# Gated attention's products in one block with its units, and key bits at other places in VectorE's queue

### What is the reference?

```
cq, ck, cv, c_lr, c_gate, dq, dk, dv, iq, ik, iw = split_cols(h @ w_in, CD_SPLITS)
log_a = jax.nn.log_sigmoid((c_lr @ wa2 + ba).astype(F32)) / GLA_TAU
o_c, s_c = gla_chunked(cq.reshape(gshp) * GLA_DK ** -0.5, ck.reshape(gshp),
                       cv.reshape(n_b, l_len, GLA_HEADS, GLA_DV), log_a.reshape(gshp), s0)
o_c = rmsnorm(o_c, gla_g) * jax.nn.silu(c_gate.astype(F32).reshape(n_b, l_len, GLA_HEADS, GLA_DV))
...
idx, valid = select_keys(indexer_scores(qib, wib, ki), q_pos, topk)
```

### What was edited?

The first block goes. Tiles 1 to 4 become units like the others: 24 products into one of the two banks, kept by ScalarE. In each unit the 16 products with `hi` weights come first, and only the first unit of a tile waits: for `hi` at its start, and for `lo` ahead of the last eight products. VectorE's 13 rounds stand at the head of its queue as before; one more round stands ahead of the sample's outputs, two more ahead of the scaling, and one between the scaling and the gating, so that four instead of eight come after the gates. ScalarE's logarithms of the decays come after it kept the first unit of values. The decays' products move to other PSUM banks.

```
 class Units:
     def features(self, pe, n, u):
...
+        one = lambda w, y, k, i: pe.matmul(ps, w[:, k, j, :], y[:, k, t:t + size], start=k == 0 and i == 0, stop=k == KD - 1 and i == 2)
+        if c == 0:
+            pe.wait_ge(W.hi_made[j], n)
+        for k in range(KD):
+            one(W.parts.hi, x.lo, k, 0)
+            one(W.parts.hi, x.hi, k, 1)
         if c == 0:
             pe.wait_ge(W.lo_made[j], n + 1)
-        if self.made >= 2:
-            pe.wait_ge(self.kept, self.made - 1)
         for k in range(KD):
-            for i, (w, x) in enumerate(passes(W.parts, S.h)):
-                last = pe.matmul(self.ps[:, self.made % 2, 0:size], w[:, k, j, :], x[:, k, t:t + size], start=k == 0 and i == 0, stop=k == KD - 1 and i == 2)
+            last = one(W.parts.lo, x.hi, k, 2)
...
+def gla_between_products(nc, S, mixed, gT, gvS, bT, dv_new, passed, keys):
...
         @block.tensor
         def _(pe):
-            units.features(pe, 5, 0)
-            units.features(pe, 5, 1)
+            for n in (1, 2):
+                for u in range(6):
+                    units.unit(pe, n, u)
+                    if (n, u) in ((1, 2), (1, 5), (2, 2)):
+                        decays.multiply(pe, 2 * (n - 1) + u // 3)
+            for n in (3, 4):
+                for t in range(QT + 1):
+                    units.unit(pe, n, t)
+            units.unit(pe, 5, 0)
+            units.unit(pe, 5, 1)
+            pe.wait_ge(decays.z_ready, 3)
             new.scores(pe)
...
         @block.scalar
         def _(act):
+            for j in range(2):
+                mixed.high(act, 1, j)
+            for n in (1, 2):
+                for u in range(6):
+                    units.keep(act, n, u)
+            units.keep(act, 3, 0)
+            decays.logarithms(act)
+            for n in (3, 4):
+                for t in range(1 if n == 3 else 0, QT + 1):
+                    units.keep(act, n, t)
+            act.wait_ge(decays.v_step, 6)
             new.exponentials(act)
...
         @block.vector
         def _(dve):
-            rounds = iter(range(keys.FIRST, keys.BITS))
+            rounds = iter(range(keys.BITS))
+            keys.start(dve)
+            dve.wait_ge(decays.loaded, 48)
+            for i in range(13):
+                keys.round(dve, next(rounds), passed)
...
             new.masked(dve)
             gla.mix(dve, 0)
+            keys.round(dve, next(rounds), passed)
             new.add_outputs(dve)
...
-            keys.round(dve, next(rounds), late)
+            for i in range(3):
+                keys.round(dve, next(rounds), late)
             for h in range(GLA_H):
                 gates.scale(dve, h)
+            keys.round(dve, next(rounds), late)
             for h in range(GLA_H):
                 gates.gate(dve, h)
             for i in rounds:
```

More of the change, by code:

```diff
@@ L2267 @@
 class KeyThresholds:
-    BITS, FIRST = 32, 13
+    BITS = 32
     GROUPS = (slice(0, 3), slice(3, 7))
@@ L2421, in __init__ @@
         self.wa, self.ba = flat[low_rank, 3 * T:3 * T + 2 * P].rearrange("r (f p) -> r f p", f=2), flat[:, 3 * T + 2 * P:3 * T + 2 * P + 2]
-        self.lrT, self.ps = bT[low_rank, 1, :], S.ps[:, 3072:4096]
+        self.lrT, self.ps = bT[low_rank, 1, :], S.ps[:, 0:1024]
         self.loaded, self.product, self.z_ready, self.a_step, self.v_step = add_sems(nc, "gate_loaded", "gate_product", "gate_z", "gate_log_step", "gate_step")
@@ L2476 @@
 class MixedWeights:
-    FIRST = 4
     AT = (CQ, CQ + 2 * P, CV, CV + 2 * P, DK_ + 2 * P, CG, CG + 2 * P, DV_, DV_ + 2 * P, DQ, DQ + 2 * P, DK_)
-    FILLS = {5: 10, 6: 0, 7: 2, 10: 4, 11: 6, 12: 8}
+    VALUES = (3, 4, 8, 9)
     def __init__(self, nc, S, ctx):
@@ L2494, in high @@
         act.activation(self.W.parts.hi[:, :, j, :], self.W.raw[:, :, j, :], ACT.Copy).then_inc(self.W.hi_made[j], 1)
[L2497 to L2556, removed]
 def token_tile(g, t, line):
@@ L2563, with __init__ @@
 class Units:
-    def __init__(self, nc, S, mixed, dvS, dv_new):
-        self.S, self.mixed, self.dvS, self.dv_new = S, mixed, dvS, dv_new
+    def __init__(self, nc, S, mixed, gT, gvS, dv_new):
+        self.S, self.mixed, self.gvS, self.dv_new = S, mixed, gvS, dv_new
+        self.tiles = {1: gT[:, 0:2], 2: gT[:, 2:4], 5: S.home[:, 10:12], 6: S.home[:, 0:2], 7: S.home[:, 2:4], 10: S.home[:, 4:6], 11: S.home[:, 6:8], 12: S.home[:, 8:10]}
         self.ps = S.ps[:, 3072:4096].rearrange("p (b c) -> p b c", b=2)
@@ L2572, in __init__, with bank @@
         self.made = self.saved = 0
+    def bank(self, pe):
+        if self.made >= 2:
+            pe.wait_ge(self.kept, self.made - 1)
+        self.made += 1
+        return self.ps[:, (self.made - 1) % 2]
     def features(self, pe, n, u):
-        (j, c), W, S = divmod(u, 3), self.mixed.W, self.S
+        (j, c), W, x = divmod(u, 3), self.mixed.W, self.S.h
         at, t, size = PIECES[c]
+        ps = self.bank(pe)[:, 0:size]
+        one = lambda w, y, k, i: pe.matmul(ps, w[:, k, j, :], y[:, k, t:t + size], start=k == 0 and i == 0, stop=k == KD - 1 and i == 2)
[4 more added lines that the diff above has]
+            one(W.parts.hi, x.hi, k, 1)
         if c == 0:
             pe.wait_ge(W.lo_made[j], n + 1)
-        if self.made >= 2:
-            pe.wait_ge(self.kept, self.made - 1)
         for k in range(KD):
-            for i, (w, x) in enumerate(passes(W.parts, S.h)):
-                last = pe.matmul(self.ps[:, self.made % 2, 0:size], w[:, k, j, :], x[:, k, t:t + size], start=k == 0 and i == 0, stop=k == KD - 1 and i == 2)
+            last = one(W.parts.lo, x.hi, k, 2)
         last.then_inc(self.done, 1)
-        self.made += 1
     def values(self, pe, n, t):
-        W, S = self.mixed.W, self.S
-        rows = P if t < QT else TS
+        W, x = self.mixed.W, self.S.h
+        ps = self.bank(pe)[0:P if t < QT else TS, 0:GW]
+        one = lambda y, w, k, i: pe.matmul(ps, token_tile(0, t, y[:, k, :]), w[:, k].rearrange("p j c -> p (j c)"), start=k == 0 and i == 0, stop=k == KD - 1 and i == 2)
+        if t == 0:
+            for j in range(2):
+                pe.wait_ge(W.hi_made[j], n)
+        for k in range(KD):
+            one(x.lo, W.parts.hi, k, 0)
+            one(x.hi, W.parts.hi, k, 1)
         if t == 0:
@@ L2593, in values, with unit, keep @@
                 pe.wait_ge(W.lo_made[j], n + 1)
-        pe.wait_ge(self.kept, self.made - 1)
         for k in range(KD):
-            for i, (x, w) in enumerate(passes(S.h, W.parts)):
-                last = pe.matmul(self.ps[0:rows, self.made % 2, 0:GW], token_tile(0, t, x[:, k, :]), w[:, k].rearrange("p j c -> p (j c)"),
-                                 start=k == 0 and i == 0, stop=k == KD - 1 and i == 2)
+            last = one(x.hi, W.parts.lo, k, 2)
         last.then_inc(self.done, 1)
[L2600 to L2604, removed]
-        act.wait_ge(self.done, self.saved + 1)
-        act.activation(self.S.home[:, self.mixed.FILLS[n] + j, t:t + size], self.ps[:, self.saved % 2, 0:size], ACT.Copy).then_inc(self.kept, 1)
-        self.saved += 1
[L2608 to L2617, removed]
+    def unit(self, pe, n, u):
+        if n in self.mixed.VALUES:
+            self.values(pe, n, u)
+        else:
+            self.features(pe, n, u)
+    def keep(self, act, n, u):
+        act.wait_ge(self.done, self.saved + 1)
+        if n in self.mixed.VALUES:
+            rows, g = P if u < QT else TS, self.mixed.VALUES.index(n) % 2
+            line = self.gvS[:, u, :] if u < QT or n < 5 else self.dv_new
+            dst, size, spent = line[0:rows, g * GW:(g + 1) * GW], GW, (0, 1) if u == QT else ()
+        else:
+            j, c = divmod(u, 3)
+            rows, (at, t, size) = P, PIECES[c]
+            dst, spent = self.tiles[n][:, j, t:t + size], (j,) if c == 2 else ()
+        act.activation(dst, self.ps[0:rows, self.saved % 2, 0:size], ACT.Copy).then_inc(self.kept, 1)
+        self.saved += 1
+        if n < len(self.mixed.AT):
+            for j in spent:
                 self.mixed.high(act, n + 1, j)
@@ L2923, in gate @@
         dve.tensor_tensor(self.cg[:, h, :], self.cg[:, h, :], self.gT[:, h, :], ALU.mult).then_inc(self.gated, 1)
-BESIDE = (((6, 1), (6, 2)), ((6, 3), (6, 4)), ((6, 5), (7, 0)), ((7, 1), (7, 2)), ((7, 3), (7, 4)), ((7, 5),), ((8, 0), (8, 1), (8, 2)), ((8, 3), (8, 4)))
-KEPT_GATES = 18
-def gla_beside_products(nc, S, mixed, gT, gvS, bT, dv_new, passed, keys):
+def gla_between_products(nc, S, mixed, gT, gvS, bT, dv_new, passed, keys):
+    CHUNKS = (((6, 1), (6, 2)), ((6, 3), (6, 4)), ((6, 5), (7, 0)), ((7, 1), (7, 2)), ((7, 3), (7, 4)), ((7, 5),), ((8, 0), (8, 1), (8, 2)), ((8, 3), (8, 4)))
+    UNITS_OF_GATES = 6 + 6 + 9 + 9 + 6 + 6 + 6
     with ExitStack() as ctx:
+        decays = Decays(nc, S, bT)
         new = GlaSample(nc, S, Carved(S.home[:, 0:4, :]), gT, bT, gvS)
@@ L2938, in gla_beside_products @@
         gates = GlaGates(nc, S, Carved(S.home[:, 4:10, :]), gT, S.home, bT)
-        units = Units(nc, S, mixed, gvS, dv_new)
```

(91 more changed lines are left out.)

### Where does the old version spend its time?

How to read it: one execution, slowest core, us unless ns; L and a number is a source line. 1 busy time by engine, 2 the same in 40 slices (tenths; PEclk the granted TensorE clock), 3 DMA queues, 4 the chain that set the end, 5 groups by cost and what they waited for, 6 DMA issues and landing times. The chain is left out here.

```text
span 3296.5 us, 47753 instructions
## 1 busy us (share of the span) xinstructions
PE 3047.3 (92%) x19749; PEld 2807.1 (85%) x19749; DVE 1536.5 (47%) x2251; ACT 920.8 (28%) x1456; POOL 153.2 (5%) x106
## 2 busy tenths in 40 slices
PE   8999789799999999997689998699889999999999
PEld 7998777599999999996488888355479999999998
DVE  4299444543322323342694869554243332342332
ACT  3155245442211111122222431464123220110110
POOL 0021100000000000000011121001100000000000
PEclk8999889899999999998698989899789999999999
DMA  5438146211111111112111010414531111111111
GB/s 157 122 126 280 47 137 192 88 55 45 45 45 45 46 43 51 42 41 83 40 39 53 14 39 15 138 56 156 173 104 45 45 45 45 45 42 48 45 47 69
DMA packets 277414, 246.50 MB, mean 75 GB/s; under 512 B 29112, under 2 KB 252281, under 8 KB 275201
## 3 DMA queue, kind: packets, MB, share of 16 engines
q1 hardware_dynamic: 263388, 198.94, 19.9%
q10 hardware_dynamic: 9894, 32.66, 2.9%
q0 software_dynamic: 4000, 13.11, 1.1%
HBM read 216.09 MB, written 62.44 MB: 84 GB/s over the span
## 5 line engine op out<-in xcount | busy, mean ns | idle before, releaser
L236 PE MATMUL ps<-h_given,w_parts_given 128*128 128x352 f32 x6048 | 979.8, 323 | 0.0
L236 PEld LDWEIGHTS ps<-h_given,w_parts_given 128*128 128x128 f32 x6048 | 979.0, 188 | 0.0
L236 PE MATMUL ps<-hidden_ffn,w_parts_given 128*128 128x352 f32 x4176 | 685.5, 326 | 21.0 <-DVE w_parts_given L212 21.0
L236 PEld LDWEIGHTS ps<-hidden_ffn,w_parts_given 128*128 128x128 f32 x4176 | 683.6, 190 | 22.0 <-issue 22.0
L212 DVE TENSOR_TENSOR w_parts_given<-w_given,w_parts_given 128x1024 fp32r<-128x1024 f32 (+2 forms) x154 | 181.8, 1181 | 625.7 <-ACT w_parts_given L208 625.7
L208 ACT ACTIVATE w_parts_given<-w_given 128x1024 fp32r<-128x1024 f32 (+2 forms) x154 | 157.9, 1026 | 915.8 <-PE ps L236 871.7
L1841 DVE TENSOR_TENSOR home<-home,ps 128x1056 f32<-128x1056 f32 (+1 forms) x64 | 80.3, 1254 | 432.5 <-PE ps L236 408.5
L2584 PE MATMUL ps<-h_given,w_parts_cd 128*128 128x352 f32 x864 | 151.2, 338 | 10.3 <-PEq L2499 6.4
L2584 PEld LDWEIGHTS ps<-h_given,w_parts_cd 128*128 128x128 f32 x864 | 148.0, 200 | 11.3 <-issue 7.2
L733 DVE SCALAR_TENSOR_TENSOR yT<-uT,taps,yT 128x1024 f32<-128x1024 f32 x120 | 152.8, 1274 | 0.0
L236 PE MATMUL ps<-h,w_parts_ab 128*128 128x352 f32 x720 | 124.0, 334 | 13.6 <-DVE h L583 9.2
(11 more groups left out here) (435 smaller groups left out, 3523.7 us busy)
## 6 DMA issues: line engine op xcount, KB each, us to landing
w_given<-in_w_ffn_gate SPq DMA_DIRECT2D x44, 512.0 KB, 3.8
w_given<-in_w_ffn_up SPq DMA_DIRECT2D x44, 512.0 KB, 3.8
kv_early<-in_cache_dsa_kv SPq DMA_DIRECT2D x60, 256.0 KB, 3.4
w_given<-in_w_ffn_down SPq DMA_DIRECT2D x32, 448.0 KB, 3.8
w_ab<-in_w_in_ab SPq DMA_DIRECT2D x26, 512.0 KB, 4.3
w_cd<-in_w_in_cd SPq DMA_DIRECT2D x24, 512.0 KB, 3.9
x_spill<-home SPq DMA_DIRECT2D x2, 4224.0 KB, 13.5
home<-x_spill SPq DMA_DIRECT2D x2, 4224.0 KB
```

The costliest lines, as they stand in the source:

```text
L236: last = pe.matmul(S.ps[:, j * 1536 + at:j * 1536 + at + size], w[:, k, j, :], x[:, k, t:t + size], start=k == 0 and n == 0, stop=k == kt ...
```

### How fast was the old version?

| what | us |
|---|---|
| median of the runs | 3290.39 |
| the profiled execution's own time; its span | 3298.15; 3296.5 |
| TensorE busy, share of the span | 3047.3, 92% |
| VectorE busy, share of the span | 1536.5, 47% |
| ScalarE busy, share of the span | 920.8, 28% |
| from 1634 to 1690 us: TensorE busy, VectorE busy | 52.97, 56.00 of 56 |
| from 1690 to 1760 us: TensorE busy, VectorE busy | 56.07, 49.91 of 70 |
| from 1760 to 1900 us: TensorE busy, VectorE busy | 133.66, 102.65 of 140 |
| from 1900 to 2045 us: TensorE busy, VectorE busy | 136.74, 118.97 of 145 |
| from 2045 to 2064 us: TensorE busy, VectorE busy | 0.15, 17.36 of 19 |

### What happened to the run time?

Faster: a run takes 0.93% less time than it did.

The changed kernel took 3254.91 us (median of 4 runs, 3253.0 to 3256.62), the kernel before 3287.91 us beside it (median of 4 runs): 33 us less, ratio 0.9907 with a 95% interval of 0.9889 to 0.9926.

The account below looks back on a forecast made before the run. TensorE was taken as the bound where the change acts, with VectorE ending the second block. TensorE's chain 14 us plus the end wait's 15 us gave about 29 us off 3290.4: 3262 us, range 3250 to 3276.

Parts of the forecast that it names:

- moving rounds takes the wait away: End of the second block: the next block's first product waits 3 to 4 us instead of 18.88, 15 us saved.
- The joints: Between weight tiles: 16 products without low parts hide about 2 us before values, 2.4 before features; some 11 us with entry.
- the removed border: Between the two merged blocks: about 5 of the 6.43 us wait saved, only ScalarE's keep and rounding remaining.
- all of TensorE's idle time between 1634 and 2045 us: Where the change acts: TensorE is the bound, and its little idle time is waits for weights between tiles.
- The logarithms' price: Behind the first unit of values: ScalarE's logarithms leave TensorE without kept banks for about 2 us, a loss.
- The finer order of tiles 1 and 2: Units 1 and 2, formerly the first block: their finer order costs about 1 us.
- the 13 to 15 us for TensorE's chain: Through the block to TensorE's last unit: ends about 13 to 15 us earlier, after taking back 3 us.
- the clock just as a danger: Way to slower: added rounds and logarithms stall TensorE over 30 us, its clock falls, about 3305 us; slower 0.02.
- VectorE's end: End of the block's masks: some 43 us earlier, near 2018, before TensorE's 2031.
- The rounds: VectorE's key bits after the gates: four of eight, 7.5 us each, move into waits; tail about 30 us shorter.
- The slack that the forecast saw: At the block's end: VectorE done near 2018, ahead of TensorE's 2031.

### Why was the prediction right, and where its sum was off?

Main cause: TensorE's chain through the gated attention's products, from the block's start (VectorE's first step of the key search there) to TensorE's last unit, became 18.6 us shorter, and VectorE's tail of key bits and masks shrank along with it, so that the norms behind the block wait 3.42 us for it instead of 18.88. The norms' first product comes 34.0 us earlier. Each half was shown alone. With four key rounds moved to places ahead of the last gating and nothing else the kernel took 3269.98 us against 3287.15; with the new block and products and the rounds left where they were it took 3275.1; with both, 3254.91.

- **VectorE ends the block before, and moving rounds takes the wait away.** Forecast: 15 us. Measured: 15.5 us between the traces of before and after, and 15.4 us with the rounds moved alone, where TensorE's last unit stayed at 419.1 us after the block's start. Right.
- **Neither half pays fully without the other.** With the rounds moved alone VectorE's last mask came 25.8 us earlier, and 15.4 us of it reached the norms, as TensorE then ended the block. With the rounds put back into their old places in the changed kernel TensorE's last unit came 19.4 us earlier than before, at 399.7 us, but the norms waited 22.99 us for VectorE, and 15.2 us reached them; by the medians the kernel gained some 12 us. It gained that much because VectorE's rounds behind the gates began 324.0 us after the block's start instead of 337.2.
- **The joints, where TensorE passes from one weight tile to the next.** The forecast was about 2 us less waiting where a tile of values follows, 2.4 where features follow and at the entry, some 11 us in all, and 5 us at the removed border. It held. Ahead of the values (tiles 3, 4 and 9) 4.61 us became 1.92, 5.92 became 4.14 and 4.41 became 2.37; ahead of the features of tile 10 3.83 became 1.50, at the entry 9.70 became 6.85, and at the border 6.43 became 1.50. Together 16.6 us. The prediction took all of TensorE's idle time between 1634 and 2045 us for waits for weights; that reading was not quite right, as TensorE also waited 4.63 us for VectorE ahead of the last chunk of the recurrence, and still does (4.64).
- **The logarithms' price.** Forecast 2 us, measured 2.51 us; as the two banks were full, TensorE waited until ScalarE kept the next unit.
- **The finer order of tiles 1 and 2.** Forecast a loss of 1 us. It cost nothing: 53.0 us before and 52.8 after. This term was wrong, if small.
- **The step that was off: the 13 to 15 us for TensorE's chain.** It came out at 18.6 us. The forecast counted waits only, and thought of the clock just as a danger. But in the first 7 us of tiles 3, 4, 5, 9 and 10 the kernel before had a granted clock of 0.76, 0.64, 0.66, 0.78 and 0.57, behind gaps of 3.8 to 6.4 us, and so ran in part or nearly all the time at the lower of its two levels (1.2 of 2.4 GHz); behind the new gaps of 1.5 to 2.5 us at these places it ran at 1.00. That gives back 2.8 us in tiles 10 to 12, 2.2 in the first two units of tile 5, 1.1 in tile 9, 2.0 in tile 4 and 1.0 in tile 3 (each less its own waits), 9.1 us in all. Against it stand about 4.8 us lost from there to tile 8, which the forecast had not counted (tile 5's start to tile 8's start took 143.3 us instead of 140.6, although its first two units were 2.2 us shorter). With a unit moved ahead of the chunks (128 tokens each), TensorE came to the second chunk's scores before VectorE had mixed them, and waited 2.54 us instead of 0.85, with slower products behind it. The wait was 2.54 us in all four traces with the new block, also where no round was added ahead of the sample's outputs, and 0.85 us in both traces with the old one, also where that round was added; so the added round is not its cause. And 64 small products of the sample took 9.48 us instead of 7.80; that the change did this is not shown, as they took 6.57 us in the same block with the rounds put back. 16.6 + 9.1 - 2.5 - 4.8 us, and 0.2 us in tiles 1 and 2, make the 18.6 us measured. The two terms that the forecast lacked are of opposite sign, and it was luck that they made up for each other in part.
- **The clock is the cause of those 9 us, and not the new order of products.** With the wait for the low part put back at each tile's start, order and block unchanged, the kernel took 3273.25 us. Its six joints grew by 13.9 us, but TensorE's chain by 23.2 us, and at the same five places the clock was 0.61, 0.58, 0.76, 0.78 and 0.56. When 22 products that nothing reads filled the gap ahead of tile 10, the clock there stayed at 1.00 and tiles 10 to 12 took 69.40 us instead of 72.20. The rule of the Trainium skill, page "TensorE: Matmul & The Clock Gate", section "What's actually happening", is that an array which has sat idle falls back to half its rate until it has been busy again; the rows of tile 10 agree. The filling was tried at tile 10 alone; at the other four places the cause rests on the granted clock with and without the longer waits. Nor does the length of a gap decide alone: in the same block with the rounds put back, the wait of 2.51 us for ScalarE was followed by 4 us at a granted clock of 0.62, and in the changed kernel the wait of 2.54 us for VectorE by 4 us at 0.61. How much of the 9 us comes back may therefore differ from one execution to the next.
- **VectorE's end.** Forecast: some 43 us earlier, 13 us ahead of TensorE. It came 34.9 us earlier, 0.4 us ahead of TensorE's last unit. The rounds gave 28.9 us (forecast 30), the gates came 10.0 us earlier (forecast 13), and the masks took 38.9 us instead of 34.9. They now run beside two of GpSimd's subtractions that used to be over. The slack that the forecast saw is not there, and that the 15 us came out in full is in this part luck: had VectorE ended some microseconds later, the norms would have waited for it again.

The removed border was by itself worth less than the 5 us that the forecast gave it. With one block, but with the low parts waited for at each tile's start, the wait at that place was 3.92 us instead of 6.43: half of the 4.93 us won there comes from beginning with the high parts. That kernel took 3273.25 us, and the one with two blocks and the same moved rounds 3269.98; the intervals against the kernel before overlap. So the single block by itself brought nothing that these runs show: the 2.5 us that it saved at that place were used up by the wait behind the logarithms (2.46 us there) and by the way from tile 5 to tile 8, which took 143.2 us instead of 140.6. Two blocks with the high parts first were not tried.

### What carries over to other kernels?

When two engines end a block nearly together, count a gain on one only up to the other's end, and look for work of the late one that fits into waits it already has. A wait of a few microseconds on TensorE costs more than its own length if its clock falls; splitting a wait in two with products between, by beginning with what is ready first, can save both. Whether the clock falls has to be read from the trace, as gaps of one length went either way here. Work that is put ahead of another engine's small steps should be checked against the next place where the two meet.

### What did the runs show of the hardware that was not expected?

TensorE's clock fell without idle time. The busy time by engine (TensorE, its weight loads, VectorE, ScalarE, GpSimd), granted clock, DMA share and GB/s of the changed kernel in four stretches, during and behind the sample's small products:

```profile
1748.80:1758.20 9.40, 9.40 (x65) 9.38 (x64) 9.37 (x16) 1.41 (x2) 3.46 (x1) 0.61 0.00 0
1758.20:1763.60 5.40, 5.40 (x41) 5.05 (x40) 5.37 (x13) 3.45 (x17) 0.00 (x0) 0.50 0.01 3
1763.60:1773.50 9.90, 9.90 (x50) 9.64 (x48) 2.58 (x3) 2.03 (x8) 0.00 (x0) 0.78 0.00 0
1773.50:1780.00 6.50, 6.50 (x67) 6.09 (x67) 1.22 (x1) 0.91 (x3) 0.00 (x0) 1.00 0.32 88
```

In the first of them 64 products of 64 rows by 4 columns ran, in the second small ones of 32 rows; TensorE counts as busy all through, and the clock is at 0.61 and then at 0.50. The 48 large products after them, in the third stretch, took 9.94 us, against 7.92 us for the 48 at the start of tile 5. So this loss does not show as a wait. It is not new: the same two groups of small products had a granted clock of 0.76 and 0.50 in the kernel before, and of 0.91 and 0.50 in the changed kernel with the rounds put back. Why the clock falls there was not tested.

Some of VectorE's steps beside GpSimd's subtractions were stretched by about 2 us. GpSimd's timeline after, in the masks:

```profile
1983.69 2.64 POOL L212 TENSOR_TENSOR w_parts_cd<-w_cd,w_parts_cd 128x1024 fp32r<-128x1024 f32 x1 [9.12 <-ACT w_parts_cd L2494]
1995.21 2.40 POOL L212 TENSOR_TENSOR w_parts_cd<-w_cd,w_parts_cd 128x1024 fp32r<-128x1024 f32 x1 [8.88 <-ACT w_parts_cd L2494]
```

VectorE's scan (a running sum along each row) that began at 1995.32 took 3.90 us, and 1.76 us before, where GpSimd was idle. The counting passes of the rounds stayed at 1.26 us for the longest line throughout, and it was the small step behind them that took the delay (2.01 us instead of 0.15 at 1972.57). The Trainium skill, page "SBUF — State Buffer", section "Who interferes with whom", says that a VectorE instruction with two inputs in SBUF, or a scalar operation without an accumulator in its faster mode, blocks against a GpSimd operation that reads SBUF, and that the form that writes out its accumulator does not; the rows here agree with both halves of it, though no row shows in which mode the small step ran.
